# Order of the attention units in a two-layer decoder trunk: score and value products of both array halves issued in turn

## The chip, the cores and the metric

One Trainium2 chip, one NeuronCore of it. The metric is the device time of one execution in microseconds (us). Engines are named as in the profile: PE (TensorE), DVE (VectorE), ACT (ScalarE), POOL (GpSimd), SP (SyncE, which issues most DMAs).

## What is computed

Two layers, each a mixer and a mixture of experts, on 512 tokens of width 1024, all in float32. The part that matters here is the mixer's two attentions:

```python
# A: sliding window, 8 query heads in 2 key/value groups, head size 64, blocks of 128 tokens
s = jnp.einsum('bnqgrd,bnkgd->bngrqk', qb, kb) * scale      # a block sees itself and the block before it
m = jnp.maximum(jnp.max(s + bias, axis=-1), sink)
p = jnp.exp(s + bias - m)
o = jnp.einsum('bngrqk,bnkgd->bnqgrd', p / (p.sum() + exp(sink - m)), vb)
# B: causal, 8 heads, query/key size 96, value size 64
s = jnp.einsum('bqhd,bkhd->bhqk', qb, k) * scale            # all earlier tokens
o = jnp.einsum('bhqk,bkhd->bqhd', jax.nn.softmax(masked(s)), v)
...
x = x + (sigmoid(gA) * (oA @ w_oa) + sigmoid(gB) * (oB @ w_ob)) @ w_o
x = x + HierMoE(RMSNorm(x))                                 # top-1 group, then top-2 of its 8 experts
```

## The kernel before, in words

Each layer runs through the same stages on one core: RMSNorm and transposes of x; the projections; the rows of attention B; the **unit phase**, with which this text deals; the output projections (`three_passes`, L1018) and their gating on DVE; the product with w_o; routing; 32 experts whose weights stream in from memory, and the combination.

**The unit phase.** Attention is cut into 48 units (`UNITS`, L374). Units 0 to 15 are of attention A: block n of 128 queries, group g of two, and jj, which takes two of the group's four heads, so a unit is two heads. Their scores are 128 wide per head for n = 0 and 256 wide otherwise. Units 16 to 47 are of attention B: one head h and one block n, with scores 128(n+1) wide. Before, A's units run over n, then g, then jj; B's over h, then n.

Three things on PE belong to a unit u. `scores(u)` (L925) makes its scores into `bank[u % 3]`. Those of A contract over 64 rows: the operands `qTA` and `kTA` hold group 0 in partitions 0 to 63 and group 1 in 64 to 127 (L940). Those of B contract over 96 rows (L949), and a bf16 product adds the causal mask (L951). `transposes(u)` (L954) turns the normalised probabilities into `bank[3 + u % 2]` (L966 for A, L970 for B), and `values(u)` (L973) multiplies them with the values into `bank[5]`. The output of values has 64 partitions: 0 to 63 for group 0 and for even heads of B, 64 to 127 for group 1 and for odd heads (L987, L994). A unit of B makes n+1 value products of 128 columns, a unit of A one (n = 0) or two of 256.

Between them work DVE (`maxima` L1345, `normalise` L1371) and ACT (`exp_unit` L619, and `probsT` L635, which copies the transposed probabilities to `pT[:, u % 4]`). A group of units, four of A or eight of B, fills `bank[5]`, and ACT's `o_out` (L643) reads it out.

All orders are written out by hand. PE goes through steps s, each with three parts: `scores(s)`, `transposes(s - 2)`, `values(s - 3)`. After each part stand the products of the branch gates (`gate_matmul`, L887, full 128x128 array, 512 columns, L901), spread evenly by `GATE_DONE` (L396), about two a step. They are the filler that gives DVE and ACT their time. DVE does `maxima(s)`, `normalise(s - 1)`; ACT `exp_unit(s)`, `probsT(s - 2)`. A float32 product is two records in the profile, each with its own weight load; a transpose is one.

At the end of the phase SP loads w_o when the last scores are done (`sp.wait_ge(sc, NU)`, L439). ACT splits the attention outputs into two parts (`oab_split`, L666), PE starts `three_passes` for m = 0 when the last `o_out` is done (L1028), and for m = 1 when POOL has the low part of the weights (L1033), which stands on POOL behind the low part of w_o's first tile.

```python
for s in range(STEPS):
    for part in range(3):
        if part == 0 and s < NU:
            scores(s)
        if part == 1 and 0 <= s - 2 < NU:
            transposes(s - 2)
        if part == 2 and 0 <= s - 3 < NU:
            values(s - 3)
        ...                              # gate_matmul up to GATE_DONE
```

Of the kernel before, what the change touches and what calls it, by code (L numbers as in the profile page):

```python
# [37 lines left out]
P = 128  # L38
D = 1024
T = 512  # L40
TT = T // P
KD = D // P
L = 2
AH, AKV, AD = 8, 2, 64
# [3 lines left out]
QK = NOPE + ROPE  # L48
# [90 lines left out]
def trunk(nc, x, attn_norm, w_in, b_gate, a_q_norm, a_k_norm, a_sinks, rel_bias, w_oa, q_a_norm,  # L139
# [6 lines left out]
    with ExitStack() as ctx:  # L146
# [179 lines left out]
        def sem(name):  # L326
# [47 lines left out]
        UNITS = [("A", n, g, jj) for n in range(TT) for g in range(AKV) for jj in range(2)] + \  # L374
                [("B", h, n, 0) for h in range(BH) for n in range(TT)]
# [15 lines left out]
        STEPS = NU + 3  # L391
        JOBS = 2 * KD
        GATE_MM = JOBS * KD
        GATES_END = STEPS - 4
# [11 lines left out]
        with nc.Fori(0, L) as l:  # L406
            with nc.Block() as block:
# [95 lines left out]
                def _(act):  # L503
# [283 lines left out]
                def _(pe):  # L787
# [137 lines left out]
                    def scores(u):  # L925
                        kind, a, b_, c_ = UNITS[u]
# [7 lines left out]
                        b = bank[u % 3]  # L934
                        if kind == "A":
                            n, g, jj = a, b_, c_
                            w = P if n == 0 else 2 * P
                            k0 = max(n - 1, 0) * P
                            for hh in range(2):
                                ins = pe.matmul(b[:, hh * w:(hh + 1) * w],  # L940
                                                qTA[g * AD:(g + 1) * AD, 2 * jj + hh, n * P:(n + 1) * P],
                                                kTA[g * AD:(g + 1) * AD, k0:k0 + w], start=True, stop=True)
                            ins.then_inc(sc, 1)
                        else:
                            h, n = a, b_
                            if u == 16:
                                pe.wait_ge(p2_te, 16)
                            w = P * (n + 1)
                            pe.matmul(b[:, 0:w], qkT[0:QK, h, n * P:(n + 1) * P], qkT[0:QK, BH + h, 0:w],  # L949
                                      start=True, stop=False)  # L950
                            pe.matmul(b[:, n * P:w], ident_bf[:, :], causal_bf[:, :],  # L951
                                      start=False, stop=True).then_inc(sc, 1)
# [792 lines left out]
```

## Time and profile before

| | |
|---|---|
| runs | 1530.87 us median of 3 (1528.23 to 1531.5) |
| profiled execution | 1528.6 us from first to last instruction; the page gives no other time for it |
| PE busy (matmul) | 1263.2 us, 83% of the span |
| PE weight loads | 700.2 us, 46% |
| DVE / ACT / POOL busy | 557.6 / 449.6 / 379.4 us |
| granted PE clock | 0.931 of full speed over the span |
| unit phase, layer 1 | from 168.25 us to the end of the last scores at 344.97 us |
| unit phase, layer 2 | from 919.82 us to 1096.54 us |

The profile is one execution, its times counted from its first instruction. A timeline row merges like instructions that follow each other: its first number is the start, the second the time until the last of them is through, the last the count. Matmuls are pipelined, so the time that one takes from the others is the distance to the start of the next row, not its own length.

### The profile page before, as it was taken

The page shows a single profiled execution, that of the slowest core. Times are in us where ns is not written, and L with a number is a line of the kernel's source. Part 1 is how long each engine was busy: PE and PEld are TensorE (multiplying, and loading weights), DVE is VectorE, ACT ScalarE, POOL GpSimd, SP SyncE. Part 2 cuts the span into 40 slices and gives each one's busy share as a digit, 9 for nine tenths or more (in the row PEclk, how much of TensorE's full clock was granted, in tenths as well). Part 3 has the DMA queues.
Part 4 walks back from the last instruction along what each step waited for, and adds up shares of the span by engine and source line. Part 5 has one row for each costly group of instructions (what it writes and reads, how often), then busy time and mean ns, then how long its engine had stood idle before and what let it go on. Part 6 is the DMA issues. An engine that isn't in the chain of part 4 may idle for free. (4 is left out here: it accounts for less than half of the span.)

```text
span 1528.6 us, 16584 instructions
## 1 busy us (share of the span) xinstructions
PE 1263.2 (83%) x5340; PEld 700.2 (46%) x5340; DVE 557.6 (36%) x1147; ACT 449.6 (29%) x1080; POOL 379.4 (25%) x484
## 2 busy tenths in 40 slices
PE   5589999998995877888639899999989768778882
PEld 4474444556773322333228544445577633323330
DVE  5236653337613211111164365533383321111113
ACT  3114443343110332223232234433521213222321
POOL 4422000005501323222246220000083023323231
PEclk9799999999995999999859999999999779999997
DMA  6520201103036899999552211101212459999994
GB/s 185 171 57 23 88 1 56 55 0 128 1 142 253 336 409 412 409 403 399 207 218 87 56 58 53 55 1 56 98 31 78 193 194 410 411 411 409 407 386 179
DMA packets 90010, 287.62 MB, mean 188 GB/s; under 512 B 16957, under 2 KB 22164, under 8 KB 80720
## 3 DMA queue, kind: packets, MB, share of 16 engines
q1 hardware_dynamic: 74384, 263.35, 45.4%
q0 software_dynamic: 10880, 16.82, 3.0%
q10 hardware_dynamic: 4672, 6.53, 1.2%
q8 instruction: 38, 0.62, 0.2%
q14 instruction: 36, 0.29, 0.1%
HBM read 280.88 MB, written 24.64 MB: 200 GB/s over the span
## 5 line engine op out<-in xcount | busy, mean ns | idle before, releaser
L1140 PE MATMUL bank<-ring,xeT 128*64 128x512 f32 x1024 | 253.7, 640 | 86.3 <-DMA ring<-w_exp_down_dram 83.2
L901 PE MATMUL bank<-hT,ring 128*128 128x512 f32 x512 | 258.3, 607 | 1.6 <-ACT gate_tanh L571 1.6
L1140 PEld LDWEIGHTS bank<-ring,xeT 128*64 128x64 f32 x1024 | 83.8, 145 | 252.2 <-issue 252.2
L1568 DVE TENSOR_TENSOR gu<-bank,gu_half 64x512 f32<-64x512 f32 x64 | 43.7, 683 | 401.5 <-ACT gu_half L736 401.5
L1640 POOL TENSOR_TENSOR w_oab_lo<-ring,w_oab_hi 128x512 fp32r<-128x512 f32 x32 | 46.3, 1468 | 353.0 <-ACT w_oab_hi L661 353.0
L1159 PE MATMUL bank<-ring,heT 128*64 128x512 f32 x512 | 124.0, 605 | 6.2 <-ACT heT L746 2.3
L736 ACT ACTIVATE gu_half<-bank 64x512 f32<-64x512 f32 x64 | 38.0, 593 | 297.7 <-PE bank L1140 297.7
L901 PEld LDWEIGHTS bank<-hT,ring 128*128 128x128 f32 x512 | 82.4, 191 | 59.8 <-issue 53.8
L1658 POOL DMA_INDIRECT gathered<-h_rows,cur_gather x72 | 75.5, 1049 | 61.6 <-POOL cur_gather L1655 61.6
L1368 DVE TENSOR_REDUCE unit_stats<-bank 128x1 f32<-128x128 f32 (+1 forms) x64 | 31.4, 491 | 156.0 <-PE bank L951 156.0
L1666 POOL DMA_INDIRECT y_rows<-y_expert,cur_scatter x64 | 65.7, 1027 | 56.6 <-POOL cur_scatter L1663 55.8
L1663 POOL COPY cur_scatter<-idx_scatter 128x1 int32 (+1 forms) x64 | 11.6, 181 | 256.2 <-ACT y_expert L754 256.2
L632 ACT ACTIVATE probs<-bank,unit_stats 128x128 f32<-128x128 f32 (+1 forms) x64 | 33.8, 528 | 133.4 <-DVE unit_stats L1369 133.4
L1020 PE MATMUL bank<-oabT_hi,w_oab_hi 128*128 128x512 f32 x128 | 50.8, 397 | 11.5 <-DVE mergedT_lo L1424 5.0
L754 ACT ACTIVATE y_expert<-bank 128x512 f32<-128x512 f32 x64 | 38.2, 597 | 74.7 <-PE bank L1159 74.7
L1159 PEld LDWEIGHTS bank<-ring,heT 128*64 128x64 f32 x512 | 31.0, 136 | 54.9 <-issue 36.6
L1611 POOL TENSOR_TENSOR c_lo<-ring,c_hi 128x512 fp32r<-128x512 f32 x32 | 48.3, 1537 | 30.7 <-ACT c_hi L551 27.5
L826 PE MATMUL bank<-c_hi,hT_hi 128*128 128x512 f32 x128 | 53.8, 420 | 0.0
L1020 PE MATMUL bank<-w_o_hi,mergedT_hi 128*128 128x512 f32 x128 | 51.5, 402 | 2.2 <-DVE mergedT_lo L1424 2.2
L994 PEld LDWEIGHTS bank<-probsT,vB 128*64 128x64 f32 x320 | 33.2, 136 | 43.9 <-ACT probsT L641 32.3
L1129 PE MATMUL bank<-cst,gathered 128*128 128x128 f32 x264 | 43.8, 289 | 10.7 <-DMA gathered<-h_rows,cur_gather 10.7
L827 PE MATMUL bank<-c_hi,hT_lo 128*128 128x512 f32 x128 | 52.1, 407 | 0.0
(195 smaller groups left out, 2137.8 us busy)
## 6 DMA issues: line engine op xcount, KB each, us to landing
ring<-w_exp_gate_dram SPq DMA_DIRECT2D x64, 1024.0 KB, 10.4
ring<-w_exp_up_dram SPq DMA_DIRECT2D x64, 1024.0 KB, 12.4
ring<-w_exp_down_dram SPq DMA_DIRECT2D x64, 1024.0 KB, 16.9
ring<-w_in_dram SPq DMA_DIRECT2D x12, 2048.0 KB, 7.9
ring<-w_o_dram SPq DMA_DIRECT2D x4, 2048.0 KB, 11.6
y_loaded<-y_rows SPq DMA_DIRECT2D x8, 1024.0 KB, 8.0
ring<-w_oa_dram SPq DMA_DIRECT2D x4, 1024.0 KB, 9.7
ring<-w_ob_dram SPq DMA_DIRECT2D x2, 2048.0 KB, 7.9
```

The lines of the kernel that those rows point to most:

```text
L826: pe.matmul(bank[i % 4][:, :], hT_hi[:, k, ts], c_hi[c][:, k, :], start=k == 0, stop=False)
L827: pe.matmul(bank[i % 4][:, :], hT_lo[:, k, ts], c_hi[c][:, k, :], start=False, stop=False)
L901: ins = pe.matmul(b[:, :], w[:, k, col:col + P], hT[:, k, :], start=k == 0, stop=k == KD - 1)
L1020: pe.matmul(out_, w_hi, x_hi, start=first, stop=False)
L1129: ins = pe.transpose(bank[j % 2][:, c * P:(c + 1) * P], g[:, c, :], ident)
L1140: ins = pe.matmul(bank[2 + j % 2][n * SLOTS:(n + 1) * SLOTS, :], xeT[:, j % 2, c, n * SLOTS:(n + 1) * SLOTS], w[:, n * 4 + c], start=c == ...
L1159: ins = pe.matmul(bank[6 + j % 2][n * SLOTS:(n + 1) * SLOTS, :], heT[:, j % 2, k, :], w[:, k, n * 512:(n + 1) * 512], start=k == 0, stop=k ...
L1568: dve.tensor_tensor(r[0:SLOTS, :], bank[2 + j % 2][0:SLOTS, :], gtmp[0:SLOTS, j % 2, :], ALU.add).then_inc(gsm, 1)
L1611: pool.tensor_tensor(c_lo[c][:, k, :], slot(c)[:, k * 512:(k + 1) * 512], c_hi[c][:, k, :].bitcast(F32), ALU.subtract).then_inc((c0_l, c1_ ...
L1640: ins = pool.tensor_tensor(wab_lo[z][:, :, m * P:(m + 1) * P], wab_tile(z, m), wab_hi[:, m % 2, z, :, :].bitcast(F32), ALU.subtract)
L1658: pool.indirect_dma_start(gath[:, j, :], None, h_dram, bass.IndirectOffsetOnAxis(cur_g[:, j:j + 1], 0), bounds_check=2 * T - 1, oob_is_err ...
L1666: pool.indirect_dma_start(y_dram, bass.IndirectOffsetOnAxis(cur_s[:, j:j + 1], 0), ye[:, j, :], None, bounds_check=4 * T - 1, oob_is_err=F ...
```

## The change

The units of A now run over n, then jj, then g, and those of B over pairs of heads, then n, then the head within the pair, so units 2i and 2i+1 always use opposite halves. PE issues the scores of two units of A together, in every even step: the first product of group 0, the first of group 1, the second of group 0, the second of group 1, into two banks. They wait for the maxima (`mx`) of the units three before them instead of their exponentials. The scores of B stay one unit a step. The values of two units are issued together in every odd step, their products alternating between the halves, one or two steps later than before: `values(s - 5)` with its neighbour. STEPS grows by one, and ACT's `o_out` moves one step back.

```diff
-        UNITS = [("A", n, g, jj) for n in range(TT) for g in range(AKV) for jj in range(2)] + \
-                [("B", h, n, 0) for h in range(BH) for n in range(TT)]
+        UNITS = [("A", n, g, jj) for n in range(TT) for jj in range(2) for g in range(AKV)] + \
+                [("B", 2 * hp + z, n, 0) for hp in range(BH // 2) for n in range(TT) for z in range(2)]
...
-        STEPS = NU + 3
+        STEPS = NU + 4
...
-        GATES_END = STEPS - 4
+        GATES_END = STEPS - 5
...
-                    for s in range(NU + 4):
-                        if 0 <= s - 4 < NU and LAST_OF[s - 4]:
-                            o_out(GROUP_OF[s - 4])
+                    for s in range(NU + 5):
+                        if 0 <= s - 5 < NU and LAST_OF[s - 5]:
+                            o_out(GROUP_OF[s - 5])
...
                         if u < 3:
                             pe.wait_ge(p2_act, 4)
                             pe.wait_ge(p2_dve, 4)
+                        elif UNITS[u - 3][0] == "A":
+                            pe.wait_ge(mx, u - 2)
                         else:
                             pe.wait_ge(ex, u - 2)
...
+                    def scores_A(u):
+
+                        scores(u)
+                        scores(u + 1)
+                        _, n, _, jj = UNITS[u]
+                        w = P if n == 0 else 2 * P
+                        k0 = max(n - 1, 0) * P
+                        for hh in range(2):
+                            for g in range(AKV):
+                                ins = pe.matmul(bank[(u + g) % 3][:, hh * w:(hh + 1) * w],
                                                 qTA[g * AD:(g + 1) * AD, 2 * jj + hh, n * P:(n + 1) * P],
                                                 kTA[g * AD:(g + 1) * AD, k0:k0 + w], start=True, stop=True)
-                            ins.then_inc(sc, 1)
+                                if hh == 1:
+                                    ins.then_inc(sc, 1)
...
-                        pe.wait_ge(te, u + 1)
+                        pe.wait_ge(te, u + 2)
...
                             for x_, kb in enumerate(kbs):
-                                ins = pe.matmul(o[g * AD:(g + 1) * AD, jj * 2 * P:(jj + 1) * 2 * P],
-                                                vA[:, kb, g * AD:(g + 1) * AD],
-                                                pT[:, u % 4, x_ * 2 * P:(x_ + 1) * 2 * P],
-                                                start=x_ == 0, stop=x_ == len(kbs) - 1)
+                                for g in range(AKV):
+                                    ins = pe.matmul(o[g * AD:(g + 1) * AD, jj * 2 * P:(jj + 1) * 2 * P],
+                                                    vA[:, kb, g * AD:(g + 1) * AD],
+                                                    pT[:, (u + g) % 4, x_ * 2 * P:(x_ + 1) * 2 * P],
+                                                    start=x_ == 0, stop=x_ == len(kbs) - 1)
...
                             for kb in range(n + 1):
-                                ins = pe.matmul(o[(h % 2) * VD:(h % 2 + 1) * VD, n * P:(n + 1) * P],
-                                                vB[:, kb, h * VD:(h + 1) * VD], pT[:, u % 4, kb * P:(kb + 1) * P],
-                                                start=kb == 0, stop=kb == n)
+                                for z in range(2):
+                                    ins = pe.matmul(o[z * VD:(z + 1) * VD, n * P:(n + 1) * P],
+                                                    vB[:, kb, (h0 + z) * VD:(h0 + z + 1) * VD],
+                                                    pT[:, (u + z) % 4, kb * P:(kb + 1) * P],
+                                                    start=kb == 0, stop=kb == n)
...
-                            if part == 0 and s < NU:
-                                scores(s)
+                            if part == 0 and s < 16 and s % 2 == 0:
+                                scores_A(s)
+                            if part == 0 and 16 <= s < NU:
+                                scores_B(s)
                             if part == 1 and 0 <= s - 2 < NU:
                                 transposes(s - 2)
-                            if part == 2 and 0 <= s - 3 < NU:
-                                values(s - 3)
+                            if part == 2 and s % 2 and 0 <= s - 5 < NU:
+                                values(s - 5)
```

What the change moves on PE in attention A, two steps with n at least 1, first as they stood. L940 are scores, L901 gate products, L966 transposes, L987 values:

```order
L940 MATMUL bank<-kTA,qTA 128x256 x2
L901 MATMUL bank<-hT,ring 128x512
L966 MATMUL bank<-cst,probs 128x128 x4
L901 MATMUL bank<-hT,ring 128x512
L987 MATMUL bank<-probsT,vA 64x256 x2
```

and now, a whole pair of steps (L945 scores, L975 transposes, L998 values):

```order
L945 MATMUL bank<-kTA,qTA 128x256 x4
L901 MATMUL bank<-hT,ring 128x512
L975 MATMUL bank<-cst,probs 128x128 x4
L901 MATMUL bank<-hT,ring 128x512 x2
L975 MATMUL bank<-cst,probs 128x128 x4
L901 MATMUL bank<-hT,ring 128x512
L998 MATMUL bank<-probsT,vA 64x256 x4
```

The five rows of before stood twice in a row; now the scores of both units stand together, then two transposes with a gate product before each, then the values of both.

In attention B on PE, one step of before (n = 3; L949 and L951 scores, L970 transposes, L994 values):

```order
L949 MATMUL bank<-qkT 128x512
L951 MATMUL bank<-causal_bf,ident_bf 128x128
L901 MATMUL bank<-hT,ring 128x512
L970 MATMUL bank<-cst,probs 128x128 x2
L901 MATMUL bank<-hT,ring 128x512
L994 MATMUL bank<-probsT,vB 64x128
```

and two steps now (L958 and L960 scores, L979 transposes, L1008 values):

```order
L958 MATMUL bank<-qkT 128x512
L960 MATMUL bank<-causal_bf,ident_bf 128x128
L901 MATMUL bank<-hT,ring 128x512
L979 MATMUL bank<-cst,probs 128x128 x3
L901 MATMUL bank<-hT,ring 128x512
L958 MATMUL bank<-qkT 128x512
L960 MATMUL bank<-causal_bf,ident_bf 128x128
L901 MATMUL bank<-hT,ring 128x512
L979 MATMUL bank<-cst,probs 128x128 x3
L901 MATMUL bank<-hT,ring 128x512
L1008 MATMUL bank<-probsT,vB 64x128 x4
```

Every step ended with one unit's values; now every second step ends with those of two.

On ACT at the end of the phase, from the last copies of transposed probabilities (L641): L673 are the splits, L650 is the last `o_out`. Before:

```order
L641 ACTIVATE probsT<-bank 128x512
L673 ACTIVATE oabT_hi<-oabT 128x512 x4
L650 ACTIVATE oabT<-bank 128x512
L673 ACTIVATE oabT_hi<-oabT 128x512 x4
L699 ACTIVATE w_o_hi_78<-ring 128x512 x2
```

and now:

```order
L641 ACTIVATE probsT<-bank 128x512 x2
L673 ACTIVATE oabT_hi<-oabT 128x512 x6
L650 ACTIVATE oabT<-bank 128x512
L673 ACTIVATE oabT_hi<-oabT 128x512 x2
L699 ACTIVATE w_o_hi_78<-ring 128x512 x2
```

Two more splits stand ahead of the last `o_out`.

## Rows read from the trace of the kernel before

**Rows 1.** The page: the span.

```profile
span 1528.6 us, 16584 instructions
```

**Rows 2.** Stretches from the first to the last scores, layers 1 and 2.

```profile
core 0: us, PE busy (x) PEld busy (x) DVE busy (x) ACT busy (x) POOL busy (x), PEclk, DMA share, GB/s
168.25:344.97 176.72, 175.67 (x676) 87.58 (x676) 72.12 (x234) 68.23 (x211) 2.49 (x2) 1.00 0.09 30
919.82:1096.54 176.72, 175.67 (x677) 87.58 (x676) 72.11 (x234) 68.24 (x211) 2.49 (x2) 1.00 0.09 30
```

**Rows 3.** PE's timeline, one step of attention A, n at least 1.

```profile
198.79 1.13 PE L940 MATMUL bank<-kTA,qTA 64*128 64x256 f32 x4
199.84 1.12 PE L901 MATMUL bank<-hT,ring 128*128 128x512 f32 x2
200.81 0.60 PE L966 MATMUL bank<-cst,probs 128*128 128x128 f32 x4
201.24 1.02 PE L901 MATMUL bank<-hT,ring 128*128 128x512 f32 x2
202.20 1.08 PE L987 MATMUL bank<-probsT,vA 128*64 128x256 f32 x4
203.20 1.13 PE L940 MATMUL bank<-kTA,qTA 64*128 64x256 f32 x4
```

**Rows 4.** PE's timeline, units with n = 0 of attention A.

```profile
168.25 1.16 PE L940 MATMUL bank<-kTA,qTA 64*128 64x128 f32 x8
169.34 2.84 PE L901 MATMUL bank<-hT,ring 128*128 128x512 f32 x6
...
177.66 0.65 PE L987 MATMUL bank<-probsT,vA 128*64 128x256 f32 x2
178.24 1.13 PE L940 MATMUL bank<-kTA,qTA 64*128 64x256 f32 x4
```

**Rows 5.** PE's timeline, values of attention B and what follows each.

```profile
245.84 0.43 PE L994 MATMUL bank<-probsT,vB 128*64 128x128 f32 x2
246.21 0.49 PE L949 MATMUL bank<-qkT 96*128 96x128 f32 x2
...
255.85 1.09 PE L994 MATMUL bank<-probsT,vB 128*64 128x128 f32 x8
256.87 1.13 PE L949 MATMUL bank<-qkT 96*128 96x512 f32 x2
```

**Rows 6.** The timeline in the experts, where halves alternate; then its first 10 ns.

```profile
500.40 1.94 PE L1159 MATMUL bank<-ring,heT 128*64 128x512 f32 x8
502.17 1.03 PE L1140 MATMUL bank<-ring,xeT 128*64 128x512 f32 x4
...
500.40 0.14 PEld L1159 LDWEIGHTS bank<-ring,heT 128*64 128x64 f32 x2 [0.26 <-ACT heT L746]
```

**Rows 7.** PE's timeline in the routing: the densest short products.

```profile
473.33 0.27 PE L1101 MATMUL bank<-routing,ones_bf 128*128 128x32 bf16 x4
```

**Rows 8.** DVE's timeline in the step of rows 3.

```profile
199.95 0.69 DVE L1358 SCALAR_TENSOR_TENSOR probs<-bank,bias 128x512 f32<-128x512 f32 x1 [1.62 <-PE bank L940]
...
202.06 0.69 DVE L1379 TENSOR_TENSOR probs<-probs,unit_stats 128x512 f32<-128x512 f32 x1
```

**Rows 9.** The timeline at the end of the phase: SP, ACT, PE, DVE.

```profile
345.30 1.00 SPq L419 DMA_DIRECT2D ring<-w_o_dram  x2
348.96 2.17 ACT L673 ACTIVATE oabT_hi<-oabT 128x512 fp32r<-128x512 f32 x4
...
351.72 0.47 PE L1020 MATMUL bank<-oabT_hi,w_oab_hi 128*128 128x512 f32 x1 [1.52 <-ACT oabT L650]
...
357.54 1.28 DVE L1417 SCALAR_TENSOR_TENSOR gate_tanh<-gate_tanh,bank 128x512 f32<-128x512 f32 x2 [2.86 <-PE bank L1022]
...
359.00 0.47 PE L1020 MATMUL bank<-oabT_hi,w_oab_hi 128*128 128x512 f32 x1 [1.57 <-POOL w_oab_lo L1640]
...
364.75 1.28 DVE L1417 SCALAR_TENSOR_TENSOR gate_tanh<-gate_tanh,bank 128x512 f32<-128x512 f32 x2 [0.97 <-PE bank L1022]
```

More of the change, by code:

```diff
@@ L925, in scores @@
                     def scores(u):
-                        kind, a, b_, c_ = UNITS[u]
                         if u < 3:
@@ L933, in scores @@
                             pe.wait_ge(tp_read, 12)
[L934 to L940, printed above, removed]
+                    def scores_A(u):
[7 more added lines that the diff above has]
+                                ins = pe.matmul(bank[(u + g) % 3][:, hh * w:(hh + 1) * w],
@@ L941, in scores @@
                                                 qTA[g * AD:(g + 1) * AD, 2 * jj + hh, n * P:(n + 1) * P],
                                                 kTA[g * AD:(g + 1) * AD, k0:k0 + w], start=True, stop=True)
-                            ins.then_inc(sc, 1)
[L944 to L952, printed above, removed]
+                                if hh == 1:
+                                    ins.then_inc(sc, 1)
@@ new lines, in scores_B @@
+                    def scores_B(u):
+                        scores(u)
+                        _, h, n, _ = UNITS[u]
+                        b = bank[u % 3]
+                        if u == 16:
+                            pe.wait_ge(p2_te, 16)
+                        w = P * (n + 1)
+                        pe.matmul(b[:, 0:w], qkT[0:QK, h, n * P:(n + 1) * P], qkT[0:QK, BH + h, 0:w],
+                                  start=True, stop=False)
+                        pe.matmul(b[:, n * P:w], ident_bf[:, :], causal_bf[:, :],
+                                  start=False, stop=True).then_inc(sc, 1)
@@ L975, in values @@
                         G = GROUP_OF[u]
-                        pe.wait_ge(te, u + 1)
-                        if (u == 0 or GROUP_OF[u - 1] != G):
+                        pe.wait_ge(te, u + 2)
+                        if u == 0 or GROUP_OF[u - 1] != G:
                             if G >= 1:
@@ L983, in values @@
                         if kind == "A":
[L984 removed]
+                            n, jj = a, c_
                             kbs = [n] if n == 0 else [n - 1, n]
                             for x_, kb in enumerate(kbs):
[L987 to L990 removed]
+                                for g in range(AKV):
[3 more added lines that the diff above has]
+                                                    start=x_ == 0, stop=x_ == len(kbs) - 1)
+                                    if x_ == len(kbs) - 1:
+                                        ins.then_inc(pvu, 1)
@@ L991, in values @@
                         else:
[L992 removed]
+                            h0, n = a, b_
                             for kb in range(n + 1):
[L994 to L997 removed]
@@ L998, in values @@
-                        if LAST_OF[u]:
-                            pe.wait_ge(pvu, u + 1)
+                                for z in range(2):
[3 more added lines that the diff above has]
+                                                    start=kb == 0, stop=kb == n)
+                                    if kb == n:
+                                        ins.then_inc(pvu, 1)
@@ L1000, in values @@
+                        if LAST_OF[u + 1]:
+                            pe.wait_ge(pvu, u + 2)
                             pe.sem_inc(pv, 1)
```

3 lines of the change are left out of this document (removed).

## The prediction

> **What bounds the kernel now.** I read the page first, then the stretches, then PE's timeline. The span is 1528.6 us [rows 1]. From the first to the last scores of the unit phase PE is busy 175.67 of 176.72 us in each layer, at granted clock 1.00, the 2.4 GHz level; DVE has 72 us and ACT 68 [rows 2]. So PE sets the length of this stretch, twice, and what PE saves in it shortens the kernel by as much, unless somebody else becomes late. What comes after hangs on the last scores: SP issues the load of w_o 0.3 us behind them, and PE's second round of output products starts 14.0 us behind them (344.97 to 359.00), released by POOL, which waits for that load first [rows 9].
>
> In the timeline the cost of a piece is the distance to the next start. A step of attention A with n at least 1 takes 4.41 us: scores 1.05, gate 0.97, four transposes 0.43, gate 0.96, values 1.00 [rows 3]. With n = 0 values take 0.58; the scores of two such units in a row take 1.09 for eight records, 0.11 a record and some 0.2 for the change to the next kind [rows 4], so 0.64 for one unit. In attention B values take 0.37 us for one product and 1.02 for four, that is 0.22 a product and 0.14 for the change [rows 5]; two and three are then 0.58 and 0.80, and the four units of a head 2.76.
>
> **What two halves in turn are worth.** In the experts the output halves already alternate: four products of 512 columns, two on each half, take 1.77 us [rows 6], 0.885 a pair, while one such product on the full array takes 0.96 with its change of kind [rows 3]. Both halves' first weight loads and products start within 10 ns [rows 6]. So a pair of opposite column halves costs what one does. I take that for all values. The bounds are this, and no gain at all inside a pair.
>
> For scores of A the halves are rows of the array, and no row shows two row halves in turn. The bounds are the same two: a pair costs one (1.05), or both (1.05 + 0.85 = 1.90, the 0.85 being the four records without their change). I take the first, since the nearest row is that of the column halves and the two units go to different banks. The Trainium skill has row halves independent as well (TensorEngine Tiling (Array Packing), Key Properties), and asks that they write different PSUM banks (Gotcha 1). By it the sum stays as it is; no run here shows it yet.
>
> **The sum, per layer, up to the last scores.**
> - Values of A: before 4 x 0.58 + 12 x 1.00 = 14.3; now half. Saved 7.2.
> - Scores of A: before 1.09 + 2 x 0.64 + 12 x 1.05 = 15.0; now 2 x 0.64 + 6 x 1.05 = 7.6. Saved 7.4.
> - Values of B: before, 28 units (seven heads) stand ahead of the last scores, 7 x 2.76 = 19.3. Now values come later and 26 units do: three pairs of heads and one pair with n = 0, 3 x 2.76 + 0.37 = 8.6. Saved 10.7, of which 1.8 is work moved behind the last scores.
> - Transposes ahead of them: two fewer by the new order, 0.2.
> - Changes of kind: in A a gate product is now followed by a gate product eight times. That saves 0 to 0.1 each; I take 0.4 in all.
>
> Together 25.9. Scores of B, masks and the 96 gate products stay.
>
> **Who may be late instead.** In A scores of two units now come at once, every 6.7 us (8.8 less 1.05 and 1.00, and the odd tenth). DVE needs 2.8 for a unit's maxima and normalising (199.95 to the end of the row at 202.06) [rows 8], 5.6 a pair, so it keeps up. The tightest wait is the second transposes of a pair: their normalisation stands on DVE behind the next pair's first maxima, which end 3.96 us after those scores start: 1.16 to DVE's start, then 2.8 [rows 3, 8]. PE gets there after 1.05 + 0.97 + 0.43 + 0.96 + 0.96 = 4.37. Slack 0.4 us; cost nothing. Scores wait for maxima a pair back, done over a microsecond before. Values of a pair stand two steps behind the later transposes, twice what they had. DVE's 72 us [rows 2] are under half of what is left of the stretch, so in B it has time. SP's gate loads hang on gate jobs, whose steps don't move.
>
> At the end two more splits stand ahead of ACT's last `o_out`: four take 2.17 [rows 9], so 1.1 later, and PE's first output products with it (351.72 to about 352.9, counted from the last scores). DVE takes their result at 357.54, so PE is through by then and with the delay by 358.6, ahead of the second round's 359.0, which hangs on the load of w_o and POOL [rows 9]. That is the cover. DVE's first merge is 1.1 later too, and DVE was idle 0.97 ahead of its second [rows 9]: 0.1 to 0.3 gets through; I take 0.3. The work moved behind the last scores lies in the same shadow.
>
> Net 25.6 a layer, 51 in both. The profiled execution goes from 1528.6 to 1477.6. The median of the runs stands 2.3 above it, so **1480 us**.
>
> **Rivals.**
> 1. *Row halves do not overlap.* Scores of A then save the changes alone: 6 x 0.2 + 0.2 = 1.4 instead of 7.4 a layer. 12 us less: 1492. For it: no row shows row halves in turn. Against it: the other kind of halves does [rows 6]. 0.12.
> 2. *Short value products are held by weight loads or issue.* In B a pair now wants a weight load and a record every 0.055 us, half of today's 0.109 [rows 5]. The experts' 512 columns [rows 6] cannot show that. The routing does, in part [rows 7]: four bf16 products, each with a load, within 0.27 less 0.19, 0.027 apart. Half-way between full and no overlap, a record every 0.08, each pair of products costs 0.32 instead of 0.22; 31 pairs a layer lie ahead of the last scores: 3.2 x 2, 1486.5. 0.12. No overlap at all there: 31 x 0.22 x 2 = 13.5, 1493.5. 0.03. The Trainium skill speaks for the first of these (TensorE: Matmul & The Clock Gate, Back-to-back issue gap): sustained load-and-multiply pairs of 128 columns run about 81 ns each. By it the time would be 1487. The routing goes against it at 27 ns [rows 7], for short bf16 products.
> 3. *PE waits for probabilities in A.* If DVE's chain is over 0.4 us longer than counted, PE idles before every second transposes. At half a microsecond more for six pairs and two layers: 6 us, 1486. 0.08.
> 4. *Slower: each change of half drains the array.* If an alternation cost what a change of kind does (0.15 for values, 0.2 for scores), a layer would pay 64 x 0.15 in B, 20 x 0.15 in A and 24 x 0.2 in scores, 17.4, and save the changes between units, 21 x 0.15 + 8 x 0.2, and the 1.8 moved, 6.6: 11 worse a layer, 1553. It decides above 0.06 us an alternation. Against it: the 10 ns of the experts [rows 6]. 0.03.
> 5. *The change does not do what it says*: the halves alternate, but PE takes them one by one at no extra price. Only the 6.6 a layer: 1518. 0.02.
>
> **The numbers.** The forecast has 0.60, with its own range 1475 to 1485. About 0.2% (3 us) is what a measurement of this kernel can tell from no change. All cases but the fourth are faster by far more: faster 0.95, same 0.02, slower 0.03. The range takes in rivals 2, 3 and 1, up to 1492, and goes down to 1474, where the changes of kind give their full 0.1 and the end lets nothing through, with the 2.7 us by which the runs shown differ.
>
> **What would show it.** The stretch from first to last scores about 151 us in each layer instead of 176.7. Scores of A: eight records in about 1.05 us, starting in twos; 1.9 is rival 1. Values of B with n = 3: sixteen records in about 1.02; 1.4 is rival 2, 1.9 no overlap, more than 2.0 rival 4. No idle of PE ahead of the transposes of A (rival 3). Second round of output products again 14.0 us after the last scores; if it is later, the end was not covered. It is wrong too if PE's clock falls in the longer idle ahead of the first output products (1.5 us before, 2.6 or more now): the rows behind it would then run at 1.2 GHz.

## The result, and the profile after

The changed kernel takes 1474.08 us, median of 4 runs (1472.93 to 1474.87); the kernel before, run beside it, 1531.18 (1528.23 to 1531.69). The ratio is 0.9626, with a 95% interval of 0.9612 to 0.964: about 57 us less, where 51 were forecast. The profiled execution has a span of 1472.4 us; before it was 1528.6 [rows 1].

The stretches of the changed kernel, the first two from the first to the last scores of each layer, the others at the end of layer 1's phase:

```profile
core 0: us, PE busy (x) PEld busy (x) DVE busy (x) ACT busy (x) POOL busy (x), PEclk, DMA share, GB/s
168.15:315.83 147.68, 145.66 (x658) 73.54 (x658) 71.93 (x234) 67.02 (x211) 2.54 (x2) 1.00 0.10 36
893.70:1041.41 147.71, 145.65 (x657) 73.55 (x657) 71.93 (x234) 67.04 (x211) 2.55 (x2) 1.00 0.10 36
...
315.90:323.50 7.60, 4.15 (x49) 2.98 (x47) 5.17 (x12) 6.48 (x14) 0.00 (x0) 1.00 0.84 289
323.50:327.20 3.70, 3.67 (x9) 2.95 (x10) 1.79 (x3) 2.12 (x4) 1.13 (x1) 0.54 1.05 387
327.20:331.00 3.80, 3.80 (x18) 3.11 (x17) 0.06 (x1) 0.13 (x1) 3.80 (x4) 1.00 0.42 155
```

Each stretch is 29.0 us shorter than in [rows 2], twice 29 is the 58 us, and about 1 us is given back at the two ends (below). DVE and ACT have the work they had, 72 and 67 us, and are still far from setting the length.

PE's timeline in attention A, n at least 1, answers to [rows 3]; a piece is again the distance to the next start:

```profile
195.46 1.13 PE L945 MATMUL bank<-kTA,qTA 64*128 64x256 f32 x8
196.53 1.12 PE L901 MATMUL bank<-hT,ring 128*128 128x512 f32 x2
197.49 0.60 PE L975 MATMUL bank<-cst,probs 128*128 128x128 f32 x4
197.92 1.88 PE L901 MATMUL bank<-hT,ring 128*128 128x512 f32 x4
199.64 0.60 PE L975 MATMUL bank<-cst,probs 128*128 128x128 f32 x4
200.08 1.02 PE L901 MATMUL bank<-hT,ring 128*128 128x512 f32 x2
201.03 1.08 PE L998 MATMUL bank<-probsT,vA 128*64 128x256 f32 x8
202.46 1.13 PE L945 MATMUL bank<-kTA,qTA 64*128 64x256 f32 x8 [0.34 <-PE bank L998]
```

Eight score records take 1.07 us (195.46 to 196.53), where four took 1.05: row halves run at once. Eight value records last 1.08 us, as long as four did. But the next scores start 1.43 after them and not 1.00: at the end of a group PE waits for its own products to finish (`pvu`, L1015), and shows 0.34 us of idle for it. The kernel before had that wait too; there it cost 0.2 us at each group's end, now 0.4 at three of the four of A and 0.26 at the others. Two gate products in a row take 1.72 (197.92 to 199.64), while a single one ahead of values takes 0.95 (200.08 to 201.03).

PE's timeline in attention B, one pair of units with n = 2 and its neighbours, answers to [rows 5]:

```profile
248.08 0.88 PE L1008 MATMUL bank<-probsT,vB 128*64 128x128 f32 x12
248.88 0.70 PE L958 MATMUL bank<-qkT 96*128 96x256 f32 x2
249.42 0.22 PE L960 MATMUL bank<-causal_bf,ident_bf 128*128 128x128 bf16 x1
249.48 1.08 PE L901 MATMUL bank<-hT,ring 128*128 128x512 f32 x2
250.39 0.27 PE L979 MATMUL bank<-cst,probs 128*128 128x128 f32 x1
250.50 1.02 PE L901 MATMUL bank<-hT,ring 128*128 128x512 f32 x2
251.36 0.60 PE L958 MATMUL bank<-qkT 96*128 96x256 f32 x2
251.80 0.22 PE L960 MATMUL bank<-causal_bf,ident_bf 128*128 128x128 bf16 x1
...
253.83 1.09 PE L1008 MATMUL bank<-probsT,vB 128*64 128x128 f32 x16
```

Twelve value records take 0.80 us (248.08 to 248.88), the price that the forecast had for one unit's six; the sixteen of n = 3 last 1.09, as one unit's eight did [rows 5]. A score product of 256 columns costs 0.54 behind values (248.88 to 249.42) and 0.44 behind a gate product (251.36 to 251.80). So it is at every width, from 128 to 512 columns: 0.33, 0.54, 0.75, 0.96 behind values, 0.22, 0.43, 0.65, 0.86 behind a gate product (0.03 less where PE has just waited at a group's end). That is a second price of a change of kind (from half-array to other products), one the forecast did not have.

The groups of PE's instructions by line over the stretch of layer 1 show where its busy time went:

```profile
line engine op names shapes xcount | busy us, mean ns | idle before us <-releasers
L901 PE MATMUL bank<-hT,ring 128*128 128x512 f32 x192 | 98.5, 606 | 0.4 <-ACT qkT L578 0.3 <-PE bank L1008 0.2
...
L1008 PE MATMUL bank<-probsT,vB 128*64 128x128 f32 x124 | 9.6, 283 | 0.0
...
L945 PE MATMUL bank<-kTA,qTA 64*128 64x256 f32 (+1 forms) x64 | 8.2, 375 | 0.7 <-PE bank L998 0.7
L998 PE MATMUL bank<-probsT,vA 128*64 128x256 f32 x56 | 7.8, 394 | 0.0
```

The scores and the values of A have as many records as before and half the busy time (16.0 and 15.5 us before, 8.2 and 7.8 now).

To compare with the sum of the forecast, I added the distances from each PE row of layer 1's stretch to the next row's start, by kind (us):

| kind | before | after | saved | forecast |
|---|---|---|---|---|
| scores A | 14.96 | 8.01 | 6.95 | 7.4 |
| values A | 15.27 | 8.73 | 6.54 | 7.2 |
| values B (140 and 124 records) | 19.98 | 9.49 | 10.49 | 10.7 |
| transposes | 13.87 | 13.64 | 0.23 | 0.2 |
| gate products | 90.44 | 87.22 | 3.22 | 0.4 |
| scores B and masks | 22.13 | 20.58 | 1.55 | 0 |
| together | | | 28.98 | 25.9 |

**The end of the phase**, layer 1, the timeline that answers to [rows 9]; the mask product of the last scores starts at 315.83:

```profile
316.21 1.00 SPq L419 DMA_DIRECT2D ring<-w_o_dram  x2
...
319.74 3.21 ACT L673 ACTIVATE oabT_hi<-oabT 128x512 fp32r<-128x512 f32 x6
...
322.85 0.58 ACT L650 ACTIVATE oabT<-bank 128x512 f32<-128x512 f32 x1
...
323.54 0.52 PE L1038 MATMUL bank<-oabT_hi,w_oab_hi 128*128 128x512 f32 x1 [2.55 <-DVE oabT_lo L1412]
323.86 0.63 PE L1039 MATMUL bank<-oabT_lo,w_oab_hi 128*128 128x512 f32 x1
324.28 0.63 PE L1040 MATMUL bank<-oabT_hi,w_oab_lo 128*128 128x512 f32 x1
...
330.44 0.39 PE L1040 MATMUL bank<-oabT_hi,w_oab_lo 128*128 128x512 f32 x1
330.67 0.39 PE L1038 MATMUL bank<-oabT_hi,w_oab_hi 128*128 128x512 f32 x1
...
330.94 1.29 DVE L1435 SCALAR_TENSOR_TENSOR gate_tanh<-gate_tanh,bank 128x512 f32<-128x512 f32 x2 [5.64 <-PE bank L1040]
```

Six splits stand ahead of the last `o_out` instead of four, 3.21 us instead of 2.17. The first output products come 7.71 us behind the last scores' mask product; before it was 6.81. And they start slowly: granted clock 0.54 from 323.50 to 327.20 (the window above), which is the 1.2 GHz level, against 1.00 in the 7.6 us ahead of it, of which PE was busy 4.15; products follow at 0.43 us instead of 0.23. So the first round is through so late that the second starts with no idle at all behind it (330.44, 330.67), 14.84 behind the mask product; before it was 14.09. DVE's last merge of the phase (`mergedT_lo`, L1442), counted the same way, comes at 60.77 instead of 60.01. In layer 2, whose mask product starts at 1041.41, PE's timeline has the first and the second round so:

```profile
1049.13 0.47 PE L1038 MATMUL bank<-oabT_hi,w_oab_hi 128*128 128x512 f32 x1 [2.55 <-DVE oabT_lo L1412]
1049.43 0.39 PE L1039 MATMUL bank<-oabT_lo,w_oab_hi 128*128 128x512 f32 x1
...
1055.96 0.47 PE L1038 MATMUL bank<-oabT_hi,w_oab_hi 128*128 128x512 f32 x1 [1.11 <-POOL w_oab_lo L1658]
```

The idle ahead of the first is the same 2.55 us, but the products follow at 0.23 from the second on: no low clock. POOL releases the second round, at 14.55 (before the change 14.38), and only 0.2 us are given back (60.47 instead of 60.30). The rest of the difference in span, about 1 us, falls into the experts, whose length varies by more than that from one profile to the next.

### The profile page after: what moved, and what is told of

The parts are those of the page before. It is cut to its first block and busy times, and to the rows that moved or that the text cites. A ratio compares the mean times of both kernels' runs of the same rounds, so it can differ in the third digit from the quotient of the medians.

```text
span 1472.4 us, 16596 instructions
## 1 busy us (share of the span) xinstructions
PE 1201.2 (82%) x5340; PEld 672.9 (46%) x5340; DVE 556.6 (38%) x1147; ACT 447.5 (30%) x1080; POOL 378.4 (26%) x484
## 5 line engine op out<-in xcount | busy, mean ns | idle before, releaser
L1158 PE MATMUL bank<-ring,xeT 128*64 128x512 f32 x1024 | 250.5, 633 | 90.0 <-DMA ring<-w_exp_down_dram 86.9
L901 PE MATMUL bank<-hT,ring 128*128 128x512 f32 x512 | 253.4, 603 | 2.4 <-ACT gate_tanh L571 1.6
L901 PEld LDWEIGHTS bank<-hT,ring 128*128 128x128 f32 x512 | 84.0, 191 | 64.1 <-issue 58.6
L1386 DVE TENSOR_REDUCE unit_stats<-bank 128x1 f32<-128x128 f32 (+3 forms) x64 | 31.5, 492 | 125.2 <-PE bank L960 125.2
L632 ACT ACTIVATE probs<-bank,unit_stats 128x128 f32<-128x128 f32 (+3 forms) x64 | 33.7, 527 | 102.3 <-DVE unit_stats L1387 102.3
L1177 PEld LDWEIGHTS bank<-ring,heT 128*64 128x64 f32 x512 | 31.1, 136 | 54.9 <-issue 36.5
L1622 POOL TENSOR_TENSOR st<-st,minus_half 128x1 f32<-128x1 f32 (+3 forms) x40 | 50.8, 1270 | 3.3
```

The source lines that it names most:

```text
L901: ins = pe.matmul(b[:, :], w[:, k, col:col + P], hT[:, k, :], start=k == 0, stop=k == KD - 1)
L1158: ins = pe.matmul(bank[2 + j % 2][n * SLOTS:(n + 1) * SLOTS, :], xeT[:, j % 2, c, n * SLOTS:(n + 1) * SLOTS], w[:, n * 4 + c], start=c == ...
L1177: ins = pe.matmul(bank[6 + j % 2][n * SLOTS:(n + 1) * SLOTS, :], heT[:, j % 2, k, :], w[:, k, n * 512:(n + 1) * 512], start=k == 0, stop=k ...
L1622: return pool.tensor_tensor(dst, dst, minus_half[:, 0:n], ALU.pow)
```

## The experiments

Each is timed beside the kernel before (medians 1531.36, 1531.98 and 1530.32 in the three groups of runs), and its ratio is given with the 95% interval. "Stretch" is that of layer 1 from the first to the last scores: 176.7 before, 147.7 with the change. Outside the two stretches the profiles differ by more than some of these effects: from layer 1's last scores to layer 2's first, `values_by_unit` and the changed kernel, which do the same there, took 573.7 and 577.9 us. So an effect of a few us is read from the stretch.

**Is it the alternation of the halves, or only that they are neighbours?** Three kernels keep everything of the change but put the products of a pair unit by unit: the values, the scores of A, and both.

`values_by_unit`:

```diff
-                            for x_, kb in enumerate(kbs):
-                                for g in range(AKV):
+                            for g in range(AKV):
+                                for x_, kb in enumerate(kbs):
...
-                            for kb in range(n + 1):
-                                for z in range(2):
+                            for z in range(2):
+                                for kb in range(n + 1):
```

> The changed kernel, but the value products of a pair stand unit by unit instead of alternating between the halves; everything else as changed. Theory (opposite column halves run at once): a pair in B costs 0.22 us more per product pair, 34 of them a layer of which 31 lie ahead of the last scores, and a pair in A 0.86 more (0.43 for n = 0): 6.8 + 6.0 = 12.8 us a layer, so about 1474 + 26 = 1500 us. A row of values of B with n = 3 (16 records) takes about 1.9 us instead of 1.09. Rival (the gain came from fewer changes of kind and from later placement alone): within 3 us of the changed kernel.

Measured: 1477.0 us (1473.08 to 1478.06), ratio 0.9651, 0.963 to 0.9671; stretch 149.9. The theory that only issue in turn overlaps would have lost over twenty microseconds and fell. The time lies where the rival, no overlap at all in the change, had it; the rows below show overlap all the same, and `same_half_pairs` settles it. The interval overlaps the changed kernel's, so the loss is read from the stretch, 2.2 us. Nearly all of it is in the values of B, 9.49 to 11.67 a layer, and of these only in the long pairs: with n = 3 1.73 us to the next start, where the change takes 1.28 (both with the wait for the group's end), with n = 2 1.07 and 0.81, and with n up to 1 the same within 0.01. The timeline of such a pair with n = 3, and its first 0.42 us alone:

```profile
252.55 1.58 PE L1008 MATMUL bank<-probsT,vB 128*64 128x128 f32 x16
254.28 0.88 PE L958 MATMUL bank<-qkT 96*128 96x384 f32 x2
...
252.55 0.65 PE L1008 MATMUL bank<-probsT,vB 128*64 128x128 f32 x4
```

Four records have started by 252.97, 0.109 apart (the second 0.160 behind the first), which is the pace of one half alone. The trace does not name a record's half, but its single starts fall into two series of that pace: one of eight records from 252.554 to 253.369, and one that begins at 253.048, 6 ns behind the first series' fifth. I read the second as the second unit, started while the first unit's last four records (two float32 products), the one just begun included, were unfinished, and not earlier. The 1.07 of n = 2 fits: two records of one half alone, 0.27 more than 0.81, and then both. In turn the halves never come to that limit.

`scores_by_unit`:

```diff
-                        for hh in range(2):
-                            for g in range(AKV):
+                        for g in range(AKV):
+                            for hh in range(2):
```

> The changed kernel, but the four score products of a pair in A stand unit by unit (both of group 0, then both of group 1). Theory (row halves run at once when they alternate): 6 pairs a layer lose 0.86 us and 2 lose 0.43: 6.0 a layer, about 1474 + 12 = 1486 us; a row of eight score records takes 1.98 instead of 1.13. Rival (the order of four products does not matter, as the queue overlaps them anyway once both halves are there: one change from half to half stands in the middle): 1474 to 1480.

Measured: 1472.52 us (1471.28 to 1473.22), ratio 0.9616, 0.9596 to 0.9637; stretch 147.7, eight score records still 1.07:

```profile
181.41 1.14 PE L945 MATMUL bank<-kTA,qTA 64*128 64x256 f32 x8
182.48 1.13 PE L901 MATMUL bank<-hT,ring 128*128 128x512 f32 x2
```

The rival held. A unit here is four records, just what may run ahead; the order within the pair is worth nothing.

`both_by_unit`, both edits:

> Both of these: no alternation anywhere, but the new order of units, the batches of two and the later values stay. It leaves what batching alone gives. By the account of the two traces (gate products 3.2 and scores of B 1.5 us a layer cheaper for fewer changes of kind, 14 to 16 exits from value blocks of 0.15, 8 from score blocks of 0.2, and 1.8 moved behind the last scores, less 1 at the end) about 9 us a layer: 1531 - 18 = 1513 us. The prediction's own terms (0.4 for the changes) would have it at 1519. Rival: batching gives nothing without alternation, 1531.

Measured: 1476.63 us (1475.03 to 1479.57), ratio 0.9647, 0.9622 to 0.9671; stretch 150.0. It adds nothing to `values_by_unit`. The 1513 expected missed by 36 us, since the edit leaves the halves neighbours, and neighbours overlap.

**Is the order alone enough?** `order_only` is the kernel before with the two new lines of UNITS (the first + lines of the change's diff) and nothing else: neighbouring units use opposite halves, but gate products and transposes stand between their products.

> The kernel before with the new order of units alone: scores and values still one unit a step. Neighbours use opposite halves, but gate products and transposes stand between them. Theory: no product overlaps another; 1531 within 2 us. Rival (a gap of one or two full-array products does not hinder overlap, or the order itself shortens waits): over 5 us faster.

Measured: 1527.3 us (1526.39 to 1528.48), ratio 0.9971, 0.9961 to 0.9981; stretch 175.4. PE's timeline in attention A:

```profile
198.05 1.13 PE L940 MATMUL bank<-kTA,qTA 64*128 64x256 f32 x4
199.11 1.13 PE L901 MATMUL bank<-hT,ring 128*128 128x512 f32 x2
...
201.46 1.08 PE L987 MATMUL bank<-probsT,vA 128*64 128x256 f32 x4
202.47 1.13 PE L940 MATMUL bank<-kTA,qTA 64*128 64x256 f32 x4
```

Scores cost 1.06 and values 1.01, as in [rows 3]. Nothing overlaps while gate products and transposes stand between the halves. The kernel is 4 us faster all the same, more than the 2 us that the theory allowed. Of these, 2.5 lie in the two stretches, most of it in the values of B, of which 132 records stand ahead of the last scores instead of 140 (19.98 to 19.10 a layer). The rest I did not trace.

**Is it the halves, or only the batches?** `same_half_pairs` issues in pairs like the change, but with the old order of units, so that both units of a pair use the same half:

```diff
-        UNITS = [("A", n, g, jj) for n in range(TT) for jj in range(2) for g in range(AKV)] + \
-                [("B", 2 * hp + z, n, 0) for hp in range(BH // 2) for n in range(TT) for z in range(2)]
+        UNITS = [("A", n, g, jj) for n in range(TT) for g in range(AKV) for jj in range(2)] + \
+                [("B", h, n, 0) for h in range(BH) for n in range(TT)]
...
-                        for hh in range(2):
-                            for g in range(AKV):
-                                ins = pe.matmul(bank[(u + g) % 3][:, hh * w:(hh + 1) * w],
+                        for jj in range(2):
+                            for hh in range(2):
+                                ins = pe.matmul(bank[(u + jj) % 3][:, hh * w:(hh + 1) * w],
...
-                            for kb in range(n + 1):
-                                for z in range(2):
-                                    ins = pe.matmul(o[z * VD:(z + 1) * VD, n * P:(n + 1) * P],
+                            for z in range(2):
+                                n = b_ + z
+                                for kb in range(n + 1):
+                                    ins = pe.matmul(o[(h % 2) * VD:(h % 2 + 1) * VD, n * P:(n + 1) * P],
```

> The changed kernel's batches of two (scores of A in even steps, values in odd ones, the later end), but with the units in the order of before, so that both units of nearly every pair use the same half. What adjacency of opposite halves is worth stands against what batching is worth. Theory A (opposite halves overlap whenever they stand next to each other, same halves never; batching saves only changes of kind): a pair of scores 1.92 us, a pair of values of A 1.86, values of B 0.22 a product; the stretch to the last scores about 165 us (176.7 before, 147.7 changed), about 1508 us. Theory B (batching itself gives the gain, for instance because the second unit's weight loads hide): under 1485. Theory C (batches without overlap are worth nothing): 1528 or more.

Measured: 1510.63 us (1507.25 to 1513.47), ratio 0.9863, 0.984 to 0.9887; stretch 166.2. PE's timeline:

```profile
196.18 1.94 PE L998 MATMUL bank<-probsT,vA 128*64 128x256 f32 x8
198.05 1.99 PE L945 MATMUL bank<-kTA,qTA 64*128 64x256 f32 x8
199.97 1.13 PE L901 MATMUL bank<-hT,ring 128*128 128x512 f32 x2
```

The same eight records take 1.87 and 1.92 us, where the change has 1.01 for values (where no group ends) and 1.07 for scores. This is theory A, so weight loads hidden by pairing alone (theory B) are out. The medians split the 57 us in two: the overlap of opposite halves is worth 36.5 (1510.63 less 1474.08), the pairing without it (with the later values that belong to it) 20.5; the stretches, twice 18.5 and twice 10.5, say the same. And the pairing's part holds the step that the forecast missed: gate products 87.24 and scores of B without their masks 18.75 a layer here, the changed kernel's 87.22 and 18.74.

**What does a change of kind cost?** `gate_inside` puts, nine times a layer, the gate product that stands ahead of a values pair of B (n at least 1) behind the pair's first two products, so that a block of values is cut in two. The same instructions in all:

```diff
+                                if kb == 0 and inside is not None:
+                                    gate_matmul(inside)
...
+                            if part == 1:
+                                held = s % 2 == 1 and 16 <= s - 5 < NU and UNITS[s - 5][2] > 0 and done < until
+                                until -= held
```

> The changed kernel, but nine times a layer the full-array gate product ahead of a pair of values of B stands behind the pair's first two products instead. No work is added; a value block is cut in two, so PE changes from full array to column halves and back once more. Theory (a change of kind costs PE what the missing term of my sum was: about 0.1 on the way in and 0.15 to 0.25 on the way out): 9 x 2 x 0.25 to 0.35, so 4 to 6 us slower than the changed kernel, about 1479. Rival (the gate products were cheaper for another reason, their place): within 1.5 us of 1474.

Measured: 1477.75 us (1476.57 to 1479.89), ratio 0.9651, 0.9635 to 0.9668; stretch 150.79, 3.11 longer, 0.35 for each of the nine. (The medians give 3.7 us for both layers, less than the 4 to 6 expected and than the 6.2 of the two stretches; the rest lies outside them.) One of them in PE's timeline:

```profile
246.00 0.60 PE L979 MATMUL bank<-cst,probs 128*128 128x128 f32 x4
246.53 0.44 PE L1008 MATMUL bank<-probsT,vB 128*64 128x128 f32 x4
246.90 1.12 PE L901 MATMUL bank<-hT,ring 128*128 128x512 f32 x2
247.95 0.66 PE L1008 MATMUL bank<-probsT,vB 128*64 128x128 f32 x8
248.54 0.70 PE L958 MATMUL bank<-qkT 96*128 96x256 f32 x2
```

The four transposes ahead of values cost 0.53 (246.00 to 246.53) where they cost 0.44 ahead of a gate product; the first piece of values has its own way out, 0.15 of its 0.37; and the gate product between the pieces costs 1.05 (246.90 to 247.95), where one that only stands ahead of values costs 0.95. That makes 0.09 + 0.15 + 0.10 = 0.34. So a block of values costs 0.1 on the row ahead of it, 0.15 on its own way out, and 0.1 on the row behind it, be that a gate product or scores of B (scores of A cost 1.06 behind values and behind a gate product alike). The two pieces, 0.37 and 0.59, cost what whole blocks of four and eight records cost in the changed kernel, so across even one gate product nothing overlaps. This is the size of the missed term: before, 44 blocks of values stood ahead of the last scores, now 21. Of 23 blocks fewer the way in gives 2.3 us, and eight fewer gate products directly behind scores of A (0.96 there, 0.86 behind another gate product) another 0.8, together 3.1 of the 3.2 measured; 15 of the fewer blocks stood ahead of scores of B and give the 1.5 there. The Trainium skill says that changing the tiling mode drains the engine (TensorEngine Tiling (Array Packing), Key Properties). The rows show a price of 0.1 to 0.2 us at such changes, which agrees; what PE does in that time they do not show.

**What is given back at the end?** `splits2` and `splits4` let only two, or four, splits stand ahead of the last `o_out` in ACT's loop:

```diff
-                            if s > GATES_END + 1 and oab_done < 7:
+                            if s > GATES_END + 1 and oab_done < (2 if s < NU + 4 else 7):
```

> The changed kernel with two of ACT's splits ahead of the last o_out instead of six, the other six behind it. Theory of the end (the last o_out waits 2 us behind splits, PE then idles 2.5 us, its clock falls to the 1.2 GHz level for 3.4 us, and DVE's first merge is late): o_out about 1.6 us earlier, first output product at +6.2 to +6.6 us behind the last scores instead of +7.7, clock 1.00, the first merge 2 us earlier; the kernel 0.5 to 2.5 us faster than the changed one, as the chain through w_o's load covers the rest. Rival (that chain covers all of it): within 0.5 us.

Measured: 1471.9 us (1469.49 to 1472.98), ratio 0.9607, 0.9591 to 0.9624. The first output products come 6.02 behind the last scores' mask product instead of 7.71, the second round at 14.21 and 14.33. DVE's last merge is at 60.15 in layer 1 and 61.83 in layer 2.

> The changed kernel with four splits ahead of the last o_out, as before the change. Same theory: first output product at about +6.8, where it was before; no fall of the clock; 0.5 to 2 us faster than the changed kernel. Rival: within 0.5 us.

Measured: 1471.17 us (1470.88 to 1474.84), ratio 0.9612, 0.9595 to 0.963. First output products at 6.67, second round at 14.06 and 14.43, last merge at 60.00 and 61.97. The windows of layer 1's end and of layer 2's second round:

```profile
314.87:330.00 15.13, 11.03 (x78) 8.40 (x77) 9.60 (x18) 10.28 (x20) 4.97 (x4) 1.00 0.78 279
...
1050.80:1054.00 3.20, 3.20 (x10) 2.49 (x9) 2.55 (x2) 0.00 (x0) 3.20 (x3) 0.53 0.00 0
```

In layer 1 the clock stays at 1.00 and the end is as it was before the change. In layer 2 it falls to 0.53 in the second round this time, and so it does in `splits2`, where a clock of 1.00 was expected. Earlier output products moved the low clock; they did not remove it. Both medians lie 2 to 3 us below the changed kernel's, with intervals that overlap.

**Is the cover behind the last scores used up?** Since values now stand behind the last scores, a few gate products could too. `gates_later1`, `gates_later2` and `gates_later3` move the last of them one, two and three steps back. The same constant starts ACT's splits, so four, two and none stand ahead of the last `o_out` there instead of six: two things change at once.

```diff
-        GATES_END = STEPS - 5
+        GATES_END = STEPS - 3
```

(that of `gates_later2`; STEPS - 4 and STEPS - 2 in the others).

> The changed kernel with the 96 gate products spread over one step more: two of them stand behind the last scores, and four splits instead of six ahead of the last o_out. Theory (the stretch to the last scores is PE's sum, and PE idles behind it in the shadow of w_o's load): stretch 147.7 - 2 x 0.86 = 146.0 us a layer, last o_out about where it was, so 3.4 us off in both layers and about 2 for the splits: 1469 to 1471. Rival (what is moved behind the last scores comes back there): within 1.5 us of 1474.

> The same, spread over two steps more: four gate products behind the last scores, two splits ahead of the last o_out. Theory: stretch about 144.3; the first output product later by up to 1 us, still covered by w_o's load (second round at +14.1 to +14.9): 1466 to 1469. Rival: the cover is used up, first round ends after the load's chain and the gain of the last two gate products is lost: 1470 to 1474.

> Spread over three steps more: five or six behind the last scores, no split ahead of the last o_out. Theory: all eight splits and the first round now stand behind the o_out, the cover is gone; second round of output products later than +15; no better than the one before, 1467 to 1472.

| | us | ratio, 95% interval | stretch | first, second round | last merge |
|---|---|---|---|---|---|
| changed kernel | 1474.08 | 0.9626, 0.9612 to 0.964 | 147.68 | 7.71, 14.84 | 60.77 |
| one step | 1471.13 | 0.9607, 0.9588 to 0.9627 | 145.96 | 7.85, 14.58 | 60.50 |
| two steps | 1468.09 | 0.9595, 0.9573 to 0.9618 | 144.25 | 8.53, 16.45 | 62.35 |
| three steps | 1471.74 | 0.9612, 0.9594 to 0.9631 | 143.47 | 10.48, 18.31 | 64.25 |

(rounds and merge of layer 1, us behind the last scores' mask product.) The first two steps back shorten the stretch by 1.7 each, two gate products. The first gives nothing back behind the last scores (and has no low clock there), the second 1.6 of the 3.4 that both save in layer 1 (60.77 to 62.35), and the third shortens the stretch by 0.8 and puts 1.9 on the merge: the cover is gone. With two steps the time lies in the 1466 to 1469 expected, but not for the reason given: the second round was to stay at 14.1 to 14.9 and came at 16.45. Two steps has the lowest median here, but its interval overlaps the changed kernel's, so it is a candidate and not a result.

## Why the prediction was right or wrong

Direction, place and the overlap of opposite halves came out as forecast; the price of a change of kind did not. The size missed by 6 us: the measured 1474.08 stands below the forecast's own 1475 to 1485, at the lower edge, 1474, of the range with its rivals, and the ratio times 1530.87 gives 1473.6, just below that. That edge left room for only 0.8 us a layer at changes of kind.

- **Who bounds the stretch.** Right. PE is busy 145.7 of 147.7 us. Its idle grew from 1.05 to 2.0 us, all of it ahead of other rows than the transposes of A, so rival 3 did not happen; DVE's slack of an estimated 0.4 us held.
- **A pair costs one.** Right for both kinds. Scores of A: eight records in 1.07 (rival 1 had 1.9). Values of B: twelve in 0.80, a record every 0.055, so rivals 2, 4 and 5 did not happen either. The Trainium skill gives about 81 ns for each load-and-multiply pair of 128 columns in a sustained stream (TensorE: Matmul & The Clock Gate, Back-to-back issue gap). The 0.055 us of two column halves at once lie below it, and the measurement decides.
- **But not because they are in turn.** The prediction spoke of halves in turn throughout. `values_by_unit` and `scores_by_unit` show that neighbours are enough as long as a unit is at most four records. Issue in turn is worth 2.2 us a layer, in the values of B with n = 2 and 3 (the medians, 2.9 for both layers, do not tell it from nothing). So the condition that the prediction set was narrower than needed.
- **Scores and values of A.** 0.45 and 0.65 a layer less than forecast. The scores lack a little because PE idles 0.26 us behind their first pair, until ACT's copy (`qkT`, L578) lets the gate product go, and each pair costs 1.07, not 1.05. The values of A end in four groups, each with PE's wait for its own products; the forecast took 1.00 throughout and had not read these rows apart (15.27 before, where it counted 14.3). The four waits were not halved but grew, from 0.2 us each to 0.4 in three of them and 0.26 in the fourth, and that makes the 0.65. Why they grew, no run tells.
- **Changes of kind: the step that failed.** It stood as one term, "0.4 in all", for the gate products of A that follow one another. It measured 4.8 a layer. The term left out that a gate product ahead of values is dearer wherever values stand, so that every block of values less saves its way in too, and that scores of B are dearer behind values. Rows that the prediction used could have told: 0.96 is a gate product's price with a change of kind [rows 3]. `gate_inside` puts 0.35 on a block of values of B; the forecast had only its 0.15 of the way out.
- **The end.** Forecast 0.3 a layer; 0.8 and 0.2 measured. The splits delayed the first output products as worked out (0.9 where 1.1 was counted), and the cover held in layer 2. In layer 1 the clock fell, which the prediction named as what would make it wrong, and the second round followed the first with no gap. This is a small miss beside the other.

The sums: 29.0 instead of 25.9 in a stretch, twice, is 6.2 more than forecast; the ends gave back 1.0 where 0.6 was taken.

## What to carry to other kernels

Look for products that use half of the array, 64 rows or 64 output partitions, and put those of opposite halves next to each other with nothing of the full array between them: the pair costs what one did. Within the pair, issue them in turn if a half has more than two float32 products; with up to two the order made no difference here. Count the blocks of half-array work in the program too, since each costs some 0.25 to 0.35 us beside its products: more than a third of this change's gain came from fewer blocks and from work moved behind the last scores, and would have come without any overlap. Do not charge a change of kind to the row behind it alone.

## What the runs showed of the hardware

- Records of one half in a row start 0.109 us apart at 128 columns. The other half's start 6 to 14 ns behind them, as soon as no more than four records of the first half, the one just begun included, stand ahead (`values_by_unit`, `scores_by_unit`). Whether the limit counts records or products of two records was not separated, since every product here had two.
- Halves of rows, writing two banks (eight records in 1.07 us), and halves of columns, writing one (twelve in 0.80), overlap alike.
- One full-array product between opposite halves, here a gate product of 512 columns, and the overlap is gone (`gate_inside`, with pieces of 0.37 and 0.59 us; with transposes and more between them, `order_only`).
- PE's clock fell to the 1.2 GHz level in layer 1 and not in layer 2 behind the same 2.55 us of idle. `scores_by_unit` and `gate_inside` have that idle in both layers, and it fell in all four. Behind 1.90 us it fell in one layer of two (`same_half_pairs`), behind 2.06 in none of four (`values_by_unit`, `both_by_unit`), and with other splits in layer 2's second round. What decides it stays open.
